# Half-wise sums, moved loads and a split output product in a two-block transformer kernel

## What was changed

It has nine parts. In the layer norms and in the mixes, VectorE takes each half of a tile when that half of the sum is full, where it took both halves at once; the last feed-forward step is ordered by halves for that. The GpSimd queue's side loads (memory, hyena's tables, the router, and what stands behind them) wait for the third step of the first feed-forward. `ada(2)` moves from behind the pool product to behind the context's turns, its loads to behind those of the second cross attention. In `moe_norm0` the context's two tiles are mixed and normed one after the other, and `ada(3)` stands between their turns. Two factors are computed before the norm they belong to. The output product of the windowed attention becomes a split product, whose weights are split between units of the attention. The last norm takes both tiles together, and its stores go out in halves from two queues.

```diff
+SW_SPLIT_UNITS = (10, 15, 20, 25)
@@ plan
-    norm("mix_norm1", before=[values(1, 1), ada(2)])
+    norm("mix_norm1", before=[values(1, 1)])
     cross_attention(1)
     norm("ctx_norm")
-    norm("xa_norm1")
+    norm("xa_norm1", before=[ada(2)])
...
-        if j == NT:
+        if j == NT + 1:
             ada(3)()
         plan.add(f"moe_norm0_t{j}", tiles=2)
...
-    plan.add("sw_out", loads=4, acc=1)
+    plan.add("sw_out", loads=8, splits=4, acc=1)
@@ sync
+            load_cross_attention(1)
             load_ada(2)
-            load_cross_attention(1)
             ffn(3)
...
-            load_rows_out(plan["sw_out"].loads, io["sw_w_out"], 2)
+            load_rows_out(plan["sw_out"].loads, io["sw_w_out"], 2, 2)
@@ tensor: tile_to_acc, out_product_split, ffn.down
-                               acc_full if fin and cb == 1 else None, ...)
+                               acc_full if fin else None, ...)
...
-                        order = [(h, j) for j in range(NT) for h in range(2)]
+                        order = [(h, j, half) for j in range(NT) for half in range(2) for h in range(2)]
@@ tensor
-            ada(2)
             cross_attention(1)
             normed_to_cols("ctx_norm", rows_h)
+            ada(2)
             normed_to_cols("xa_norm1", read=False)
...
+            normed_to_cols("moe_norm0", rows_h, tiles=[NT], read=False)
             ada(3)
-            normed_to_cols("moe_norm0", rows_h, tiles=range(NT, 2 * NT))
+            normed_to_cols("moe_norm0", rows_h, tiles=[NT + 1])
...
-            all_read(plan["sw_cols"].tiles)
-            out_product("sw_out")
+            out_product_split("sw_out", "sw_cols")
@@ scalar
-            attention("sw_att", SW_HQ, sw_exps, lambda j: 4, turned_p=sw_turned)
-            rows_to_cols("sw_cols")
+            attention("sw_att", SW_HQ, sw_exps, lambda j: 4, turned_p=sw_turned,
+                      between={u: (lambda k=k: weight_high("sw_out", k)) for k, u in enumerate(SW_SPLIT_UNITS)})
+            for j in range(NT):
+                split_tiles(plan["sw_cols"].tiles + 2 * j, j)
@@ vector: layer_norm
-                    dve.wait_ge(acc_full, NT * use + j + 1)
...
-                        for h in range(2):
-                            x = rows_x[:, j, h * 512:(h + 1) * 512]
-                            ins = nc.vector.scalar_tensor_tensor(out=x, in0=x, scalar=x_scale, in1=acc[:, 2 * j + h, :], ...)
-                        ins.then_inc(acc_read, 1)
...
                     for h in range(2):
-                        step(nc.vector.bn_stats(stats[:, j, h, :], rows_x[:, j, h * 512:(h + 1) * 512]))
+                        half = rows_x[:, j, h * 512:(h + 1) * 512]
+                        if prepare is None:
+                            dve.wait_ge(acc_full, 2 * (NT * use + j) + h + 1)
+                            ins = nc.vector.scalar_tensor_tensor(out=half, in0=half, scalar=x_scale, in1=acc[:, 2 * j + h, :], ...)
...
+                        step(nc.vector.bn_stats(stats[:, j, h, :], half))
@@ vector: mod_norm
+                        if free is not None and i >= NT:
+                            dve.wait_ge(acc_full, 2 * NT * (plan[free].acc + 1))
                         step(nc.vector.tensor_tensor(h, x, factor, ALU.mult))
...
-                    if out_bias:
+                    mix_first = out_bias and s != streams[-1]
+                    if mix_first:
                         for i in mine:
                             mix(i, scale)
                         give_back(2)
                     for i in mine:
-                        if mix is not None and not out_bias:
+                        if mix is not None and not mix_first:
                             mix(i, scale)
@@ vector: add_product.mix
-                    dve.wait_ge(acc_full, NT * at.acc + j + 1)
-                    nc.vector.tensor_tensor(mix_tmp, acc[:, 2 * j:2 * j + 2, :]..., scale, ALU.mult)
-                    step(nc.vector.tensor_tensor(rows_x[:, i, :], rows_x[:, i, :], mix_tmp, ALU.add))
+                    for h in range(2):
+                        c = slice(h * 512, h * 512 + 512)
+                        dve.wait_ge(acc_full, 2 * (NT * at.acc + j) + h + 1)
+                        ins = nc.vector.tensor_tensor(mix_tmp[:, c], acc[:, 2 * j + h, :], scale[:, c], ALU.mult)
...
+                        step(nc.vector.tensor_tensor(rows_x[:, i, c], rows_x[:, i, c], mix_tmp[:, c], ALU.add))
@@ vector
+                if streams == 2:                 # before the last expert
+                    mod_factor(param_row(0), param_row(1))
...
-            ffn(3)
+            ffn(3, after=lambda: mod_factor(param_row(2), param_row(3)))
...
-            mod_norm("mod_norm0", [0])
+            mod_norm("mod_norm0", [0], ahead=True)
...
-            attention("sw_att", SW_HQ, sw_begin, sw_weigh, SW_HD)
+            attention("sw_att", SW_HQ, sw_begin, sw_weigh, SW_HD,
+                      between={u: (lambda k=k: weight_low("sw_out", k)) for k, u in enumerate(SW_SPLIT_UNITS)})
+            for j in range(NT):
+                cols_low(plan["sw_cols"].tiles + 2 * j, j)
...
-            mod_norm("last_norm", [0], last=True)
+            last_norm()
@@ gpsimd
             for j in range(NT):
                 pool.wait_ge(x_landed[j], 16)
+            pool.dma_start(pos_i[:, :], io["pos_cols"]).then_inc(small_landed, 16)
...
+            pool.wait_ge(silu_ready, plan["ffn0"].silu + 2 * FFN_HEAD)
             pool.dma_start(rows_x[:, NT:2 * NT, :], io["mem"][0]...).then_inc(mem_landed, 16)
...
-            rows_until(before_ctx)
-            store_mods(2)
             rows_until(before_ctx + 3)
...
+            rows_until(before_ctx + 5)
+            store_mods(2)
```

More of the change, by code:

```diff
@@ L357, in make_plan @@
     plan.add("sw_cols", tiles=4)
-    plan.add("sw_out", loads=4, acc=1)
+    plan.add("sw_out", loads=8, splits=4, acc=1)
     norm("moe_norm1")
     plan_moe(plan, 1)
-    plan.add("last_norm", rows=NT, norms=NT)
+    plan.add("last_norm", rows=2 * NT, norms=1)
     return plan
@@ L591, in filled, with store_half @@
             eng.wait_ge(tile_full[t % 4], t // 4 + 1 + more)
+        def store_half(eng, j, half):
+            c = slice(half * 512, half * 512 + 512)
+            eng.wait_ge(rows_ready, plan["last_norm"].rows + 2 * j + half + 1)
+            eng.dma_start(out[j * P:(j + 1) * P, c], rows_h[:, j, c]).then_inc(out_landed, 16)
         def read_out(eng, t, more=0):
@@ L842, in _ @@
             load_ada(5)
-            load_rows_out(plan["sw_out"].loads, io["sw_w_out"], 2)
+            load_rows_out(plan["sw_out"].loads, io["sw_w_out"], 2, 2)
             experts(1)
             for j in range(NT):
-                sp.wait_ge(rows_ready, plan["last_norm"].rows + j + 1)
-                sp.dma_start(out[j * P:(j + 1) * P, :], rows_h[:, j, :]).then_inc(out_landed, 16)
-            sp.wait_ge(out_landed, 16 * NT)
+                store_half(sp, j, 0)
+            sp.wait_ge(out_landed, 16 * 2 * NT)
         @block.tensor
@@ L927, in tile_to_acc @@
                             mm(acc[:, 2 * j + cb, :], x(kk, j), w[:, k, :], kk == 0, fin,
-                               acc_full if fin and cb == 1 else None, done=int(last and k == 3))
+                               acc_full if fin else None, done=int(last and k == 3))
             def split_done(stage, k):
@@ L1021, in out_product_split @@
                                     mm(acc[:, 2 * j + cb, :], xs[xp][:, kk, c], ws[wp][:, k, :],
-                                       kk == 0 and not wp and not xp, fin, acc_full if fin and cb == 1 else None,
+                                       kk == 0 and not wp and not xp, fin, acc_full if fin else None,
                                        done=2 * int(bool(wp and j == NT - 1 and k == 3)))
@@ L1059, in down @@
                     high, low = parts(n, 2)
-                    order = [(h, j) for h in range(2) for j in range(NT)]
+                    order = [(h, j, half) for h in range(2) for j in range(NT) for half in range(2)]
                     if last:
-                        order = [(h, j) for j in range(NT) for h in range(2)]
[L1063 to L1070, removed]
+                        order = [(h, j, half) for j in range(NT) for half in range(2) for h in range(2)]
+                    for h, j, half in order:
+                        final = last and h == 1
+                        b, c = (2 * u + h) % 4, slice(half * 512, half * 512 + 512)
+                        mm_split(acc[:, 2 * j + half, :],
+                                 (gated_high[:, b, j * P:(j + 1) * P], gated_low[:, b, j * P:(j + 1) * P]),
+                                 (high[:, h, c], low[:, h, c]), u == 0 and h == 0, final,
+                                 acc_full if final else None, done=2 * int(h == 1 and j == NT - 1 and half == 1))
                 def run(events, tb, lb, it, tper, lper):
@@ L1617, in _ @@
             pe.wait_ge(hy_landed, 16 * 3)
+            pe.wait_ge(router_landed, 16)
```

(156 more changed lines are left out.)

8 lines of the change are left out of this document (1 added, 7 removed).

## The program it belongs to

```python
def first_block(x, mem, ...):                    # a = DEEPNORM_ALPHA
    for i in range(DEPTH):                       # DEPTH = 2
        x = layer_norm(a * x + 0.5 * swiglu_ffn(x, ffn_w_in[i, 0], ffn_w_out[i, 0]), ...)
        h = diff_attention(x, ...) if i == 0 else pool_mixer(x, ...)
        x = layer_norm(a * x + h, ...)
        x = layer_norm(a * x + memory_cross_attention(x, mem, xa_wq[i], xa_wkv[i], xa_wo[i]), ...)
        x = layer_norm(a * x + 0.5 * swiglu_ffn(x, ffn_w_in[i, 1], ffn_w_out[i, 1]), ...)
    return x

def second_block(x, c, ctx, c_ctx, ada_w, ada_b, ...):
    lat, cx = x, ctx
    for layer in range(DEPTH):
        mod_l = split(silu(c) @ ada_w[layer] + ada_b[layer], 6)        # the conditioning product
        mod_c = split(silu(c_ctx) @ ada_w[layer] + ada_b[layer], 6)
        h_l = rms_norm(lat, norm1_w[layer]) * (1.0 + mod_l[1]) + mod_l[0]
        h_c = rms_norm(cx, norm1_w[layer]) * (1.0 + mod_c[1]) + mod_c[0]
        y_l, y_c = hyena_mixer of each if layer == 0 else swa_mixer(h_c, h_l, ...)   # y_c only in layer 0
        lat = lat + mod_l[2] * y_l
        h_l = rms_norm(lat, norm2_w[layer]) * (1.0 + mod_l[4]) + mod_l[3]
        lat = lat + mod_l[5] * expert_choice_ffn(h_l, ...)             # 16 experts of 3 x 1024 x 1024
        # in layer 0 the same three lines for cx with mod_c
    return rms_norm(lat, final_norm_w)
```

## The kernel as it stood

| | |
|---|---|
| time, median of 3 runs | 2722.34 us (2721.66 to 2726.86) |
| profiled execution: time, span | 2722.44 us, 2720.4 us |
| TensorE busy | 2485.6 us (91%) |
| VectorE busy | 1447.2 us (53%) |
| ScalarE busy | 497.1 us (18%) |
| read from memory | 708.69 MB, 261 GB/s over the span |
| mean granted TensorE clock | 0.961 |

### Profiler output for the unedited kernel

How to read it: one execution, slowest core, us unless ns; L and a number is a source line. 1 busy time by engine, 2 the same in 40 slices (tenths; PEclk the granted TensorE clock), 3 DMA queues, 4 the chain that set the end, 5 groups by cost and what they waited for, 6 DMA issues and landing times. The chain is left out here.

```text
span 2720.4 us, 37012 instructions
## 1 busy us (share of the span) xinstructions
PE 2485.6 (91%) x14566; PEld 1707.7 (63%) x14566; DVE 1447.2 (53%) x2326; ACT 497.1 (18%) x942; POOL 122.7 (5%) x134
## 2 busy tenths in 40 slices
PE   7999999999999998999999799999998987777776
PEld 7997777999899588997676333333334863333333
DVE  6768554876876468767887622222234442112113
ACT  0004424100100141003321111111110631111111
POOL 1000000000000000003221100000000000000000
PEclk9999999999999998998999999999999998888888
DMA  7567642555555655561224899999996438999997
GB/s 253 186 217 281 244 147 93 182 186 200 170 186 204 249 173 190 186 202 61 62 62 163 326 410 422 422 422 422 422 421 271 171 120 328 422 421 422 422 422 309
DMA packets 234145, 712.29 MB, mean 262 GB/s; under 512 B 12645, under 2 KB 134517, under 8 KB 178624
## 3 DMA queue, kind: packets, MB, share of 16 engines
q1 hardware_dynamic: 223328, 676.37, 64.5%
q0 software_dynamic: 9856, 32.16, 3.4%
q10 hardware_dynamic: 864, 2.40, 0.2%
HBM read 708.69 MB, written 2.20 MB: 261 GB/s over the span
## 5 line engine op out<-in xcount | busy, mean ns | idle before, releaser
L858 PE MATMUL work<-ring,scratch 128*64 128x512 f32 (+1 forms) x3008 | 553.6, 640 | 107.0 <-DMA ring<-in_moe_up 66.0
L858 PE MATMUL work<-rows_h_parts,ring_parts 128*128 128x256 f32 x3072 | 550.4, 285 | 18.9 <-DVE ring_parts L2192 8.4
L858 PEld LDWEIGHTS work<-rows_h_parts,ring_parts 128*128 128x128 f32 x3072 | 477.2, 194 | 23.2 <-issue 9.8
L858 PEld LDWEIGHTS work<-ring,scratch 128*64 128x64 f32 (+1 forms) x3008 | 145.6, 126 | 491.3 <-issue 281.0
L858 PE MATMUL work<-cols_x_parts,ring_parts 128*128 128x256 f32 x1536 | 414.3, 285 | 0.0
L2192 DVE TENSOR_TENSOR ring_parts<-ring,ring_parts 128x2048 fp32r<-128x2048 f32 x132 | 302.6, 2292 | 4.5
L858 PEld LDWEIGHTS work<-cols_x_parts,ring_parts 128*128 128x128 f32 x1536 | 287.3, 194 | 1.5
L858 PE MATMUL acc<-ring_parts,rows_h_parts 128*128 128x512 f32 x896 | 264.2, 391 | 0.0
L2748 DVE COPY scratch<-work 128x512 f32<-128x512 f32 x32 | 22.1, 691 | 370.2 <-PE work L858 370.2
L858 PE MATMUL work<-scratch 128*128 128x256 f32 (+4 forms) x1040 | 196.0, 376 | 6.4 <-issue 4.2
L858 PEld LDWEIGHTS acc<-ring_parts,rows_h_parts 128*128 128x128 f32 x896 | 165.1, 188 | 33.2 <-issue 1.0
(11 more groups left out here) (307 smaller groups left out, 2926.4 us busy)
## 6 DMA issues: line engine op xcount, KB each, us to landing
ring<-in_moe_down SPq DMA_DIRECT2D x128, 1024.0 KB, 25.9
ring<-in_moe_up SPq DMA_DIRECT2D x127, 1024.0 KB, 26.3
ring<-in_moe_gate SPq DMA_DIRECT2D x121, 1024.0 KB, 25.1
ring<-in_ffn_w_in SPq DMA_DIRECT2D x88, 1024.0 KB, 6.1
ring<-in_ada_w SPq DMA_DIRECT2D x48, 1024.0 KB, 12.0
ring<-in_ffn_w_out SPq DMA_DIRECT2D x44, 1024.0 KB, 6.6
ring<-in_xa_wkv SPq DMA_DIRECT2D x16, 1024.0 KB, 6.7
ring<-in_da_w_qkv SPq DMA_DIRECT2D x12, 1024.0 KB, 6.5
```

The lines of the kernel that those rows point to most:

```text
L858: ins = nc.tensor.matmul(o, lhsT, rhs, start=start, stop=stop, **kw)
```

## Expected

TensorE was taken to bound the first half, expert-weight transfers both expert stages. Gains of 5 + 5 + 4 + 2.5 + 1.5 + 2 + 1.5 = 21.5 us gave 2701 us, between 2690 and 2711 us.

## Timing with the edit

The kernel needs nearly the same time, 0.31% less.

The changed kernel takes 2715.07 us (median of 6 runs, 2713.39 to 2717.22), the kernel before beside it 2724.93 us (2721.66 to 2727.76). The ratio is 0.9969, 95% interval 0.9959 to 0.998. That is faster by 9.9 us, where 21.5 were forecast (2701 us, between 2690 and 2711 us). In the profiled executions the span went from 2720.4 to 2712.6 us, and the mean granted TensorE clock from 0.961 to 0.966.

A forecast was written before the change was run, and what follows sets the result against it.

The forecast's parts named there:

- moved conditioning product: Behind the context's turns, ahead of the last feed-forward: the product fills a wait for a norm, 4 us gained.
- norms ahead of the first experts: Context's first norm starts under the conditioning product; TensorE's 4.70 us wait for the second norm shrinks, 2.5 us gained.
- strongest way to slower: Eight conditioning loads keep last feed-forward's weights out some 20 us, four splits stretch attention 14 us: near 2735 us.
- The start: First feed-forward: holding back side loads removes most of TensorE's 7.24 us wait, 5 us, perhaps 2 more from the clock.
- half-wise sums: Layer norms: first half's addition and statistics move under the second half's matmuls; four norms counted, 5 us gained.
- factors ahead: Norms: factors computed ahead of the norm they belong to give 1.5 us.
- split output product: Windowed attention's output product: 27.70 us becomes 21.9 us, 5.8 us less; 2 us remain after splitting its weights.
- four splits of its weights: Inside the windowed attention: each split costs about 1 us on ScalarE and VectorE.
- The end: Kernel's end: the joint last norm and halved stores give 1.5 us.

## Looking back

### Why the prediction was too fast

The prediction summed 21.5 us of gain and gave 2701 us, no less than 2690 and no more than 2711; the kernel came to 2715.07 us, 9.9 us under before. The step that failed and makes the miss is the moved conditioning product: "Behind the context turns it fills a wait for a norm. I count 4 us, as its eight loads now stand ahead of the last feed-forward's weights." A smaller one, 2.5 us for the norms ahead of the first experts, did not last. Below, a lead is how much earlier than before a row of the changed kernel comes.

- **The moved conditioning product, forecast +4 us, cost about 9 us.** Taking it out of the pool's norm won its time: the lead over before grew from 11.9 to 18.2 us up to the context's norm, 6.3 us. In its new place it lost 17.4 us. With the product, its loads, its copy and its store put back alone the kernel took 2706.47 us, 8.6 us less than the changed kernel's 2715.07 us. From +4 to about -9 us is more than the whole shortfall, 11.6 us (21.5 forecast, 9.9 measured).
- **The main cause of the loss is the order of VectorE's own work.** Ahead of the second cross attention's norm VectorE's program splits the first weights of the last feed-forward. Before the change those weights lay in the ring by then, and the split took 3.5 us (1015.02 to 1018.57 us) without a wait. The change put the eight loads of the conditioning product ahead of them, VectorE stood 12.78 us for weights that the norm does not need, and ScalarE and TensorE (15.72 us) stood behind it. With only that split moved behind the norm, and the loads left as they were, the kernel took 2700.62 us, 14.5 us less than the changed kernel.
- **That the product can fill the wait was right.** In that kernel TensorE's lead over before grew from 10.8 us at the pool's output product (909.55 against 920.39 us) to 14.5 us at the start of the last feed-forward (1018.95 against 1033.42 us), 3.6 us. The norm's start without the split's 3.5 us ahead of it is in this; no run moved the split with the product put back, so the product's own share stays open.
- The Trainium skill, page "TensorE: Matmul & The Clock Gate", section "Architectural detail: the array is 16× 32×32, not 1× 128×128", says that ScalarE and VectorE work through their queues strictly first in, first out. The trace agrees: the norm's first addition, whose sum was full by 1000.08 us at the latest, ran at 1012.99 us, behind the split.
- **The prediction's strongest way to slower had the right loads and the wrong mechanism.** It said that the eight loads would keep the last feed-forward's first weights out for some 20 us. The weights were there for the split at 1009.52 us. With the split behind the norm the feed-forward began at 1018.95 us, 14.5 us earlier than before the change (1033.42 us), with the same eight loads ahead of its weights. What was kept out was the norm.
- **The start** was put at 5 us, with 2 us more left to the range for the clock. The wait of 7.24 us vanished and the clock granted in the first 49 us went from 0.90 to 1.00; the feed-forward's first output product came 8.9 us earlier. Right, and under-sized.
- **The half-wise sums** (each half of a tile added as soon as it is full) were put at 5 us over four norms. By TensorE's rows the lead grew from 8.9 us at the first output product to 11.9 us at the pool's output product (908.49 against 920.39 us), 3.0 us, and 2.7 of them at the first norm alone (from 204.25 against 213.17 us to 217.71 against 229.37 us). There TensorE's wait for VectorE's parts fell from 2.58 to 0.56 us, and the turns behind it took 2.12 us at a granted clock of 1.00 (212 to 218 us) instead of 3.38 us at 0.79 in the mean (before, 221 to 229 us). At the norm ahead of the second experts the wait fell from 6.74 to 5.62 us. That makes 4.1 us, the clock's part included, near the size, but at two norms and not over four; no run takes the halves alone.
- **The norms ahead of the first experts** were put at 2.5 us. The first expert began 9.3 us ahead of before where the first norm had been 6.0 us ahead, so 3.3 us were won. But at the first norm behind the stage the lead was only 4.5 us, and 1.3 of these are a factor computed ahead; by TensorE's last products of the stage it was 3.2 us (2025.46 against 2028.71 us). So this gain did not outlast the stage. The weights move at 422 GB/s in the mean of the stage, as the windows view of the changed kernel shows (us; busy time of each engine; granted clock, DMA share, GB/s):

```profile
1574.00:2030.00 456.00, 436.45 (x2304) 162.76 (x2304) 127.97 (x265) 67.43 (x123) 0.00 (x0) 1.00 1.01 422
```

- The expert loads behind the conditioning product's slots were issued as late as before, in the changed kernel

```profile
1543.03 3.12 SPq L724 DMA_DIRECT2D ring<-in_moe_down  x4
```

- and before

```profile
1542.82 4.10 SPq L718 DMA_DIRECT2D ring<-in_moe_down  x4
```

- so the moved product may have kept the transfers back. With that product put back alone these loads were issued at 1535.08 us, 8 us earlier, but the loads behind them no earlier, and the kernel took 2713.62 us, too near to the changed kernel's 2715.07 us to tell. Why this term of 2.5 us did not last stays open.
- **The factors ahead** were put at 1.5 us for two of them. One shows: the lead grew from 1.4 to 2.6 us between the last feed-forward's norm and the norm behind it. The other brought the root behind the first experts 1.3 us closer to the addition ahead of it, but TensorE got nothing of that: its lead went from 3.2 us at the stage's last products to 1.7 us behind that norm (2044.55 against 2046.25 us).
- **The split output product** was put at 21.9 us and took 21.9 us instead of 27.7 us. That part was right. The four splits of its weights were put at 4 us of the attention and cost 2.4 us: TensorE's lead of 1.7 us in front of them (2121.04 against 2122.75 us) had become a lag of 0.7 us where the product began (2204.09 against 2203.40 us). So the split product brought 3.4 us, where 2 were counted.
- **The end** was put at 1.5 us: from the end of the last experts' addition to the end of the span it was 11.4 us (2720.4 - 2708.97) and is 9.7 us (2712.6 - 2702.90). Right.

### What to carry to other kernels

When a load moves ahead of others in a queue that all share, look up every engine that waits for one of the loads behind it, and what stands behind that wait in the engine's own program. Work done ahead (a split, a copy) pays only while its input is sure to lie there; else it belongs behind the work that can already run. The Trainium skill, page "DMA: Bandwidth & Descriptors", section "Rules for kernel authors", gives it as a rule to issue a transfer early and to wait on its semaphore late; the runs agree: the split moved later with its wait, and the transfers as they were, took the kernel from 2715.07 to 2700.62 us.

### What was not expected

- One line of VectorE's order was worth 14.5 us, more than the whole change had brought (9.9 us).
- The leads won far ahead of the expert stages passed through both of them, as the prediction had assumed: with the split behind the norm 16.5 us at the second cross attention's norm were 18.0 us at the last norm, although the transfers run at 422 GB/s in the first stage. What was won directly ahead of the first stage did not last.
- Between 1240 us and the first experts the lead grew in a stretch that the change hardly touches: from 2.6 to 6.0 us in the changed kernel, from 16.0 to 20.1 us with the split behind the norm, but only from 13.0 to 14.1 us with the conditioning product put back. Most of the difference lies in one place: 32 turns, ahead of which TensorE stood 1.84 us in all four kernels. Before (first row) and with the product put back (5.47 us) they ran at a granted clock of 0.74 in the mean, between the levels of 1.2 and 2.4 GHz, in the changed kernel (second row) and with the split behind the norm (3.84 us) at 1.00, the 2.4 GHz level:

```profile
1493.10 5.46 PE L858 MATMUL work<-ring 128*128 128x128 f32 x32 [1.84 <-DVE ring L2614]
...
1489.32 3.84 PE L863 MATMUL work<-ring 128*128 128x128 f32 x32 [1.84 <-DVE ring L2682]
```

- That is 1.6 us in one execution of each kernel. Why the clock was lower in two of them is open.
